# Two heads in each column half of one value product, four heads at once

## The diff under test

Each fourth step now holds one value product of four heads: 512 moving columns (two probability slots, two apart), even heads in the lower column half and odd heads in the upper, in one whole PSUM bank. It takes four matmul instructions, as the product of two heads did. Squares are taken of the whole bank at once; GpSimd sums them in two additions for each eight heads instead of three; scaled parts of two pairs follow each other in one step, and residuals come in two consecutive steps.

```diff
-        if g >= 5 and g % 2:
-            steps.append(("pv", (g - 5) // 2))
+        if g >= 7 and g % 4 == 3:
+            steps.append(("pv", (g - 7) // 4))
...
         def head_bank(j):
-            return ps[:, OB + j % 2, 0:256]
+            return ps[:, OB + j // 2 % 2, j % 2 * 256:(j % 2 + 1) * 256]
...
-                def squares_sum(n, b):
+                def squares_sum(n):
-                    pool.drain()
-                    pool.wait_ge(o_sq.sem, o_sq.at(layer, 4 * n + b + 1))
-                    block = o_squares[:, b // 2, b % 2 * 256:(b % 2 + 1) * 256]
-                    first = o_squares[:, 0, 0:256]
-                    if b < 3:
-                        pool.tensor_tensor(first, first, block, ALU.add)
-                    else:
-                        pool.tensor_tensor(o_total, first, block, ALU.add).then_inc(o_sq_sum.sem, 1)
+                    pool.wait_ge(o_sq.sem, o_sq.at(layer, 2 * n + 2))
+                    pool.tensor_tensor(o_squares[:, 0, :], o_squares[:, 0, :], o_squares[:, 1, :], ALU.add)
+                    pool.drain()
+                    pool.tensor_tensor(o_total, o_squares[:, 0, 0:256], o_squares[:, 0, 256:512],
+                                       ALU.add).then_inc(o_sq_sum.sem, 1)
...
-                    if g >= 8 and g % 8 in (0, 2, 4):
-                        squares_sum((g - 8) // 8, 1 + g % 8 // 2)
+                    if g >= 12 and g % 8 == 4:
+                        squares_sum((g - 12) // 8)
...
                     if g >= 4:
-                        act.wait_ge(pv_done.sem, pv_done.at(layer, g // 2 - 1))
+                        act.wait_ge(pv_done.sem, pv_done.at(layer, g // 4))
...
-                    act.activation(o_squares[:, b // 2, b % 2 * 256:(b % 2 + 1) * 256], head_bank(j), ACT.Square).then_inc(o_sq.sem, 1)
+                    if b % 2 == 0:
+                        act.activation(o_squares[:, b // 2, :], ps[:, OB + j // 2 % 2, :], ACT.Square).then_inc(o_sq.sem, 1)
...
-                    if g >= 5 and g % 2:
-                        heads_hi((g - 5) // 2)
+                    if g >= 7 and g % 4 == 3:
+                        heads_hi((g - 7) // 2)
+                        heads_hi((g - 7) // 2 + 1)
...
-                    dve.wait_ge(ot_hi.sem, ot_hi.at(layer, j + 1))
+                    dve.wait_ge(ot_hi.sem, ot_hi.at(layer, j // 2 * 2 + 2))
...
-                    if g >= 6 and g % 2 == 0:
-                        heads_lo((g - 6) // 2)
+                    if g >= 8 and g % 4 in (0, 1):
+                        heads_lo((g - 8) // 4 * 2 + g % 4)
...
+                        q = step[1]
+                        k, s, b = pair(2 * q)
+                        pe.wait_ge(pt_dve.sem, pt_dve.at(layer, 2 * q + 2))
+                        pe.wait_ge(pt_act.sem, pt_act.at(layer, 2 * q + 2))
...
-                            pe.wait_ge(ot_split.sem, ot_split.at(layer, j - 1))
+                            pe.wait_ge(ot_split.sem, ot_split.at(layer, 2 * q - 2))
                         for kb in range(2):
                             for odd in range(2):
-                                ins = pe.matmul(head_bank(j)[HD * odd:HD * odd + HD, :],
+                                ins = pe.matmul(ps[HD * odd:HD * odd + HD, OB + q % 2, :],
                                                 vbuf[:, k, 2 * s + kb, b // 2 * HD:(b // 2 + 1) * HD],
-                                                probs_t[:, (2 * j + odd) % 4, kb * 256:(kb + 1) * 256],
+                                                probs_t[:, odd::2, kb * 256:(kb + 1) * 256],
                                                 start=(kb == 0), stop=(kb == 1), skip_group_check=True)
```

More of the change, by code:

```diff
@@ L253, in encoder @@
         pt_act = sig("pt_act", GROUPS // 2)
-        pv_done = sig("pv_done", GROUPS // 2)
-        o_sq = sig("o_sq", GROUPS // 2)
+        pv_done = sig("pv_done", GROUPS // 4)
+        o_sq = sig("o_sq", GROUPS // 4)
         o_sq_sum = sig("o_sq_sum", 4)
@@ L447, in _ @@
                     if s == 24:
-                        sp.wait_ge(pv_done.sem, pv_done.at(layer, GROUPS // 2))
+                        sp.wait_ge(pv_done.sem, pv_done.at(layer, GROUPS // 4))
                         sp.dma_start(ln_g, bcast(ln1_g[bass.ds(layer, 1)].rearrange("a n -> (a n)"))).then_inc(norm_landed.sem, 16)
@@ L604, in _ @@
                         body_lo(20 + g - 29)
-                for b in range(1, 4):
-                    squares_sum(3, b)
+                squares_sum(3)
                 body_lo(22)
@@ L726, in heads_hi @@
                     kind, s, b = pair(j)
-                    act.wait_ge(pv_done.sem, pv_done.at(layer, j + 1))
+                    act.wait_ge(pv_done.sem, pv_done.at(layer, j // 2 + 1))
                     if j >= 4 and b == 0:
                         act.wait_ge(o_sq_sum.sem, o_sq_sum.at(layer, j // 4))
-                    if j >= 4 and b == 3:
+                    if j >= 4 and b == 2:
                         act.wait_ge(tr_full.sem, tr_full.at(layer, TR["sumsq", j // 4 - 1] + 1))
-                    act.activation(o_squares[:, b // 2, b % 2 * 256:(b % 2 + 1) * 256], head_bank(j), ACT.Square).then_inc(o_sq.sem, 1)
+                    if b % 2 == 0:
+                        act.activation(o_squares[:, b // 2, :], ps[:, OB + j // 2 % 2, :], ACT.Square).then_inc(o_sq.sem, 1)
                     if j == 0:
@@ L1034, in probs_evac @@
                     if g >= 4:
-                        dve.wait_ge(pv_done.sem, pv_done.at(layer, g // 2 - 1))
+                        dve.wait_ge(pv_done.sem, pv_done.at(layer, g // 4))
                     dve.tensor_copy(probs_t[:, g % 4, :], ps[:, TRB + u % 2, :]).then_inc(pt_dve.sem, 1)
@@ L1165, in _ @@
                         rotate(2, (g - 3) // 4)
+                heads_lo(14)
                 heads_lo(15)
@@ L1385, in _ @@
                     elif kind == "pv":
[L1386 to L1390, removed]
+                        q = step[1]
+                        k, s, b = pair(2 * q)
+                        pe.wait_ge(pt_dve.sem, pt_dve.at(layer, 2 * q + 2))
+                        pe.wait_ge(pt_act.sem, pt_act.at(layer, 2 * q + 2))
+                        if q < 2:
                             pe.wait_ge(down_free.sem, down_free.at(layer, -2))
                         else:
-                            pe.wait_ge(ot_split.sem, ot_split.at(layer, j - 1))
+                            pe.wait_ge(ot_split.sem, ot_split.at(layer, 2 * q - 2))
                         for kb in range(2):
                             for odd in range(2):
-                                ins = pe.matmul(head_bank(j)[HD * odd:HD * odd + HD, :],
+                                ins = pe.matmul(ps[HD * odd:HD * odd + HD, OB + q % 2, :],
                                                 vbuf[:, k, 2 * s + kb, b // 2 * HD:(b // 2 + 1) * HD],
-                                                probs_t[:, (2 * j + odd) % 4, kb * 256:(kb + 1) * 256],
+                                                probs_t[:, odd::2, kb * 256:(kb + 1) * 256],
                                                 start=(kb == 0), stop=(kb == 1), skip_group_check=True)
```

## The computation

```python
def attend(qblk):
    s = jnp.einsum('bqkgd,bskd->bkgqs', qblk, k)
    p = jax.nn.softmax(s, axis=-1)
    return jnp.einsum('bkgqs,bskd->bqkgd', p, v)
...
o = jnp.concatenate([rms_norm(oa, out_gain_a, NORM_EPS), rms_norm(ob, out_gain_b, NORM_EPS)], -1)
return o.astype(x.dtype) @ w_out
```

## The kernel as it stood

| measure | value |
|---|---|
| time, median of 3 runs | 1206.19 us (1206.14 to 1206.91) |
| time of the profiled execution | 1206.9 us |
| its span | 1205.1 us |
| TensorE busy | 1190.5 us, 99% |
| weight loads busy | 973.8 us, 81% |
| GpSimd / VectorE / ScalarE busy | 594.3 / 535.7 / 491.0 us |
| share of the ending chain on TensorE | 96% |
| of it in the value products' line | 3% |

### Profiler output for the unedited kernel

The page is one execution under the profiler, slowest core; times in us unless marked ns, Lnnn a source line. Parts: engine busy times, 40 slices in busy tenths (PEclk is TensorE's granted clock), DMA queues, the critical chain, the costliest instruction groups (busy, mean ns, idle before and its releaser), DMA issues.

```text
span 1205.1 us, 17816 instructions
## 1 busy us (share of the span) xinstructions
PE 1190.5 (99%) x5800; PEld 973.8 (81%) x5800; DVE 535.7 (44%) x1104; ACT 491.0 (41%) x899; POOL 594.3 (49%) x342
## 2 busy tenths in 40 slices
PE   7999999999999999999999999999999999999997
PEld 6887778888888888888878777788888888888886
DVE  7777857532112134212577787474221112431128
ACT  3457763244334333323144767433443333332321
POOL 6665854465444444344255757634644444434442
PEclk9999999999999999999999999999999999999999
DMA  6321223444333332232132212433433323222331
GB/s 222 88 72 53 88 61 98 127 130 129 104 88 91 100 105 99 76 99 97 53 90 70 75 32 71 140 105 89 139 113 96 104 87 104 88 87 91 106 104 70
DMA packets 123430, 115.79 MB, mean 96 GB/s; under 512 B 7392, under 2 KB 98528, under 8 KB 123360
## 3 DMA queue, kind: packets, MB, share of 16 engines
q1 hardware_dynamic: 123360, 114.92, 31.2%
HBM read 112.81 MB, written 2.10 MB: 95 GB/s over the span
## 4 chain that ended last, share of the span: by engine, by line
PE 96%; DVE 1%; POOL 1%; DVEq 1%; issue 1%; DMA 1%; ACT 0%; SPq 0%; ACTq 0%
PE ps L1230 29%; PE ps L1231 29%; PE ps L1232 28%; PE ps L1396 3%; PE ps L1382 3%; PE ps L1370 1%; PE ps L1372 1%; PE ps L1353 1%; PE ps L1240 1%; DMA x<-in_x_prompt_dram 1%; POOL w_lo L543 1%; POOL ln_r L539 0%; PE ps L1407 0%; DVEq L881 0%; PE ps L1452 0%
## 5 line engine op out<-in xcount | busy, mean ns | idle before, releaser
L533 POOL TENSOR_TENSOR w_lo<-raw,w_hi 128x1024 fp32r<-128x1024 f32 x192 | 462.2, 2410 | 411.8 <-ACT w_hi L641 411.8
L1230 PE MATMUL ps<-xt_hi,w_hi 128*128 128x512 f32 x704 | 273.9, 389 | 0.0
L1231 PE MATMUL ps<-xt_lo,w_hi 128*128 128x512 f32 x704 | 273.9, 389 | 0.0
L1232 PE MATMUL ps<-xt_hi,w_lo 128*128 128x512 f32 x704 | 273.9, 389 | 0.0
L641 ACT ACTIVATE w_hi<-raw 128x1024 fp32r<-128x1024 f32 x192 | 202.1, 1056 | 132.9 <-PE ps L1232 61.9
L1230 PE MATMUL ps<-w_hi,stat 128*128 128x512 f32 x480 | 188.0, 392 | 0.0
L1232 PE MATMUL ps<-w_hi,stat 128*128 128x512 f32 x480 | 187.0, 390 | 0.0
L1231 PE MATMUL ps<-w_lo,stat 128*128 128x512 f32 x480 | 187.0, 390 | 0.0
L1230 PEld LDWEIGHTS ps<-xt_hi,w_hi 128*128 128x128 f32 x704 | 132.1, 188 | 27.7
L1231 PEld LDWEIGHTS ps<-xt_lo,w_hi 128*128 128x128 f32 x704 | 132.1, 188 | 27.5
L1232 PEld LDWEIGHTS ps<-xt_hi,w_lo 128*128 128x128 f32 x704 | 132.1, 188 | 27.1
(11 more groups left out here) (123 smaller groups left out, 1342.8 us busy)
## 6 DMA issues: line engine op xcount, KB each, us to landing
raw<-in_w_up_dram SPq DMA_DIRECT2D x88, 512.0 KB, 3.8
raw<-in_w_down_dram SPq DMA_DIRECT2D x44, 512.0 KB, 3.3
raw<-in_w_in_dram SPq DMA_DIRECT2D x26, 512.0 KB, 3.7
raw<-in_w_out_dram SPq DMA_DIRECT2D x16, 512.0 KB, 3.8
raw<-in_w_ple_gate_dram SPq DMA_DIRECT2D x16, 512.0 KB, 3.9
scratch<-in_ln_g_dram SPq DMA_DIRECT2D x5, 512.0 KB, 4.6
scratch<-in_ln_b_dram SPq DMA_DIRECT2D x5, 512.0 KB, 6.2
raw<-in_w_ple_dram SPq DMA_DIRECT2D x4, 512.0 KB, 3.7
```

What stands on the lines that cost most here:

```text
L533: pool.tensor_tensor(w_lo[:, n, :], raw[:, n % RAW, :], w_hi[:, n, :].bitcast(F32), ALU.subtract).then_inc(w_split.sem, 1)
L1230: pe.matmul(out, a[0], b[0], start=first, stop=False)
L1231: pe.matmul(out, a[0], b[1], start=False, stop=False)
L1232: return pe.matmul(out, a[1], b[0], start=False, stop=last)
```

## A guess before measuring

The prediction took the tensor engine in attention as the bound: sixteen fewer products at 0.27 us save 4.3 us, less 0.2 to 0.4 us a layer at attention's end, giving 1202.4 us, range 1200.2 to 1205.2.

## On the chip

Slower: a run takes 0.77% more time than it did.

The changed kernel takes 1215.80 us (median of 4 runs, 1213.84 to 1217.45) beside 1206.55 us of the kernel before in the same session: ratio 1.0077, 95% interval 1.0066 to 1.0089. It is slower by about 9 us. The traced execution of it, one of the two quicker ones (1214.25 us), has a span of 1212.4 us, 7.3 us above the 1205.1 us of before. What follows accounts for these 7.3 us; the other 2 us lie between executions of one and the same kernel, and their cause stays open.

What follows compares the result with a forecast made beforehand.

Steps and rivals of the forecast that it cites:

- TensorE is full in the attention stretch, so what shortens its sequence reaches the end: Between 60 and 230 us TensorE is busy 169.94 of 170 us, so shortening its sequence shortens the kernel unless a wait opens.
- order and buffers hardly hinder it: In attention, a product's last transposes lie one step ahead, probability slots already refilled behind it, output banks free several steps early.
- A product has 0.27 us that does not grow with columns, 4.3 us in all: Of each 1.15 us value product about 0.27 us is fixed; thirty-two products become sixteen, 16 x 0.27 = 4.3 us less.
- The check of the buffers: Around the value products, refilling the four probability slots stood behind the product already, and output banks come free several steps early.
- The end of attention costs 0.2 to 0.4 us a layer: Behind the last product the scalar engine handles four heads before evacuating the next product: about 0.2 to 0.4 us a layer.
- The way to slower: Scalar-engine bursts delay exponentials, so scores wait 0.5 us in each of sixteen steps: 8 us, net 1210 us; chance of slower 0.08.
- the argument against: Against delayed exponentials in attention: the scalar engine is only 56% busy there, 95.13 of 170 us.

## Looking back

### Why the prediction was wrong

The forecast was 1202.4 us, between 1200.2 and 1205.2, and faster with a chance of 0.68; the kernel takes 1215.8 us against 1206.5.

*TensorE is full in the attention stretch, so what shortens its sequence reaches the end.* This was the failing step: new waits were put at nothing but the end of attention, because "order and buffers hardly hinder it". TensorE was full before because the value product of every odd step covered chains on the other engines for which a step without one is too short. A step without a product lasts 2.30 us, one with it 3.45. Of the two chains followed in the trace of before, the exponentials that free a scores bank ended 0.13 us before TensorE came for it, and the splitting that frees a transposition bank 0.88 us; a product is 1.15 us long. Taking the product out of every second odd step left these steps at 2.30 us of work, and TensorE waited there and in the step behind, 5.2 us in each layer, where it had waited for nothing. The main cause of the slower time is this uneven spacing. With the products put back into every odd step and all else of the change kept, the kernel took 1208.6 us and all but 0.6 us a layer of those waits were gone; with two separate products of the old size together in each fourth step it took 1214.2 us with the same waits as the change. TensorE's order alone makes these 5.6 us, net of 4.8 us that the second arrangement saves. Evening out the steps in another way, with the projection's quarters moved ahead, took 1212.3 us: the old waits went and others came on the vector engine's queue, so that remedy did not bring the time back. What the uneven spacing would cost without the bunched work behind the products was not run; in one place, the sum of squares, both were needed for the wait.

*A product has 0.27 us that does not grow with columns, 4.3 us in all.* Right in size: four heads cost 2.00 us instead of 2.30, 0.30 for each of 16 products, 4.8 us. The sum counts products, and that is right, but the reason given was half as many instructions, and that is wrong. Sixteen passes of 256 columns in a row take 1.88 us, eight of 512 take 1.86, so it is paid on going into and out of a product, and joining the columns adds nothing.

*The check of the buffers.* That refilling a probability slot stood behind the product anyway, and that output banks come free early, was right; no wait of TensorE up to the last scores goes back to them. But only what the product itself needs was checked. What other engines had been doing while a product ran, and who would wait for it without, was not.

*The end of attention costs 0.2 to 0.4 us a layer.* Too small: it costs 0.67. The scalar engine's queue behind the last product in the changed kernel:

```profile
180.21 0.60 ACT L729 ACTIVATE hbuf<-ps 128x512 f32<-128x512 f32 x1 [2.26 <-PE ps L1395]
180.70 1.02 ACT L732 ACTIVATE stat<-ps,zero,o_gain 128x256 fp32r<-128x256 f32 x2
181.60 1.09 ACT L737 ACTIVATE hbuf<-ps 128x512 f32<-128x512 f32 x2
```

The same queue before:

```profile
176.70 0.38 ACT L732 ACTIVATE hbuf<-ps 128x256 f32<-128x256 f32 x1 [1.41 <-PE ps L1396]
...
177.43 0.60 ACT L740 ACTIVATE hbuf<-ps 128x512 f32<-128x512 f32 x1
```

The bank that TensorE wants next is evacuated from 181.60 us, 1.39 us after the square began; with two heads it was 177.43 - 176.70 = 0.73 us. The difference is the wait.

*The way to slower: bursts on the scalar engine delay the exponentials in every fourth step, net 1210 us.* The direction came true, and the 8 us of waits put on it are near the 10 or so found, but by another mechanism, so that the size is near is luck. Up to the last scores, the first and longest wait, 0.82 us before the scores of step 6, comes before any value product has run. With the bunched work kept and the products spread again the loss is 2 us. And the argument against, that the scalar engine is busy 56% of the stretch, did not bear on it: the chain between one scores and the next use of its bank passes through the queues of two engines, and its end decides, not their busy share.

### What to carry to other kernels

Before moving a block of work out of a step of a software pipeline, list what the other engines finish while it runs, and compare the longest chain from each buffer's write to its next use with the step that remains; an engine shown as 99% busy can be just covering such chains. Measure the spacing by the lengths of single steps, not by busy shares of the stretch: here every engine had less work and the time grew. Here two short products side by side saved as much as one long one, so try the cheaper edit first and alone.

### What the runs showed of the hardware

Into how many passes the moving columns were cut did not matter in the value product: a pass of 512 columns lasts 592 ns in the trace and one of 256 columns 379, and four heads take 1.86 us in eight of the one and 1.88 us in sixteen of the other. The Trainium skill's TensorEngine Tiling (Array Packing), section Instruction Overhead, gives every matmul an overhead of about 60 cycles, and says of it that one column takes as long as 60. As a charge on each pass the runs do not show it for these passes in a row: eight more of them cost 0.02 us together. As a least duration it is not tested, since no pass here is that short. What does cost is the way in and out: 0.30 us for each product of this shape that is saved.
